# Output projection of a hybrid RG-LRU / gated-linear-attention step with tokens as rows, from operands split into high and low parts

## What was changed

The output projection now has the merged tokens as the stationary operand and rows of w_out as the moving one, so its result has tokens on partitions and channels along the free axis. For the 128 prompt tokens both operands are split (ScalarE makes the high parts, GpSimd the low parts of weight tiles 0 and 1, VectorE all other low parts), and three float32r products per 128 input channels give 512, 256 and 256 output columns in turn. The 8 sample tokens are done in float32 in the four quadrants of 32 partitions, 256 output channels in each. The low part of weight tile 2 is made by VectorE ahead of the last tile of "ya" (`out_a(7)`), those of tiles 3 to 7 among the gated sums of "yb". ScalarE's Square sums along the row as it goes, the final norm has one number per row, and its gain comes as a whole matrix by DMA, as does the residual with tokens as rows. The y outputs are three transfers where they were two. Some semaphores are merged, and a few buffers move, without other effect on the order.

```diff
@@ -141,6 +142,11 @@
         rstd = take("rstd", [P, TOK], F32)
         vvs = at("vvs", [P, DV], F32, 9 * 4096)
         ktTs = at("ktTs", [P, DK], F32, 9 * 4096 + 1024)
+        xres = at("xres", [P, YW], F32, 5 * 4096)
+        yf = at("yf", [P, YW], F32, 5 * 4096 + 4 * YW)
+        fng = at("fng", [P, YW + P], F32, 5 * 4096 + 8 * YW)
+        same_row = fng[:, YW:YW + P]
+        assert 12 * YW + 4 * P <= 4 * 4096
         pads = at("pads", [P, 512], F32, 9 * 4096 + 1536)
         atts = pads[:, 2 * P:3 * P].rearrange("p (h n) -> p h n", n=QUAD)
         ktbs = pads[:, 3 * P:4 * P].rearrange("p (h n) -> p h n", n=QUAD)
...
@@ -190,18 +198,17 @@
-        vv = xf[:, 0:2, 512:1024]
+        def wo_hi(k):
+            return xa[:, k, 0:D]
...
@@ -258,6 +268,14 @@
         osq = at("osq", [P, HEADS * DV], F32, o_gla + 4096)
         oos = at("oos", [P, DV], F32, o_gla + 8192)
         osqs = at("osqs", [P, DV], F32, o_gla + 12288)
+        lows = (at("lows0", [P, 3, D], F32R, o_xn), at("lows1", [P, 5, D], F32R, o_gla))
+        assert o_xn + 3 * 4096 <= o_x and 5 * 4096 <= top[0] - o_gla
+
+        def wo_lo(k):
+            return lows[0][:, k, :] if k < 3 else lows[1][:, k - 3, :]
+
+        def ysq(n, width):
+            return xf[:, 12 + n, 512:512 + width]
         assert 16384 <= top[0] - o_gla
 
 
...
@@ -293,30 +311,33 @@
+        def wo_raw(k):
+            return tile_at(N_WO + k).rearrange("p a b -> p (a b)")
...
@@ -378,7 +399,10 @@
-                src = t["w_values"][m - N_V] if N_V <= m < N_YA else t["w_tiles"][source_of(m)]
+                if N_V <= m < N_YA:
+                    src = t["w_values"][m - N_V]
+                else:
+                    src = t["w_out_rows"][m - N_WO] if m >= N_WO else t["w_tiles"][source_of(m)]
...
@@ -443,20 +467,19 @@
             sp.wait_ge(s["job_done"], N_YA)
-            sp.dma_start(xres[:, :, :], t["x_own"]).then_inc(s["xres_in"], 16)
+            sp.dma_start(xres[:, :], t["x_residual"]).then_inc(s["xres_in"], 16)
+            sp.dma_start(fng[:, :], t["final_norm"]).then_inc(s["xres_in"], 16)
             for m in range(N_YB, N_TILES):
                 load(m)
             sp.wait_ge(s["kv_ok"], HEADS)
             sp.dma_start(out["gla_prompt"], st[:, :, :]).then_inc(s["outs"], 16)
             sp.wait_ge(s["kvs_ok"], HEADS)
             sp.dma_start(out["gla_sample"], st0[:, :, :]).then_inc(s["outs"], 16)
-            for g in range(2):
-                sp.wait_ge(s["yn_ok"], g + 1)
-                if g == 1:
-                    sp.wait_ge(s["yn_last"], 1)
-                tiles = slice(4 * g, 4 * g + 4)
-                sp.dma_start(out["y"][:, tiles], yf[:, tiles, :]).then_inc(s["outs"], 16)
-            sp.wait_ge(s["outs"], 16 * 5)
+            sp.wait_ge(s["yn_ok"], 1)
+            sp.dma_start(out["y_sample"], yf[:, D:YW]).then_inc(s["outs"], 16)
+            sp.wait_ge(s["yn_ok"], 2)
+            sp.dma_start(out["y"][:, 512:D], yf[:, 512:D]).then_inc(s["outs"], 16)
+            sp.wait_ge(s["outs"], 16 * 6)
 
 
...
@@ -509,15 +532,9 @@
 
-            for i in range(1, KT - 1):
-                pool.wait_ge(s["ysq_ok"], i + 1)
-                if i > 1:
-                    pool.wait_ge(s["ysum_ok"], i - 1)
-                pool.tensor_tensor(ysq[:, 0, :], ysq[:, 0, :], ysq[:, i, :], ALU.add).then_inc(s["ysum_ok"], 1)
-            pool.wait_ge(s["yg_ok"], KT)
-            pool.wait_ge(s["yrs_ok"], 1)
-            pool.tensor_tensor(yf[:, KT - 2:KT, :], yf[:, KT - 2:KT, :], yrs[:, :].rearrange("p (o n) -> p o n", o=1).to_broadcast([P, 2, OWN]),
-                               ALU.mult).then_inc(s["yn_last"], 1)
+            for k in range(2):
+                pool.wait_ge(s["wo_hi"], k + 1)
+                pool.tensor_tensor(wo_lo(k), wo_raw(k), wo_hi(k).bitcast(F32), ALU.subtract).then_inc(s["wo_lo"], 1)
 
 
...
@@ -879,17 +896,28 @@
                 own_product(N_YB + i, y_bank(i), 0, zgs)
-            for i in range(KT):
-                if i < 4:
-                    pe.wait_ge(s["yb_ok"], i + 5)
-                else:
-                    pe.wait_ge(s["y_ok"], i - 3)
-                own_product(N_WO + i, y_bank(i), 0, mg, lambda k: (s["mg_ok"], k + 1))
+            def rows_out(bank, cols, first=False):
+
+                for k in range(KT):
+                    if first:
+                        pe.wait_ge(s["wo_lo"], k + 1)
+                        pe.wait_ge(s["mg_lo"], k + 1)
+                    ins = product(ps[:, bank, 0:cols.stop - cols.start], mgh[:, k, 0:CHUNK], mgl[:, k, 0:CHUNK], wo_hi(k)[:, cols], wo_lo(k)[:, cols],
+                                  k == 0, k == KT - 1)
+                ins.then_inc(s["y_done"], 1)
+
             pe.wait_ge(s["kvs_ok"], HEADS)
-            pe.wait_ge(s["ysum_ok"], KT - 2)
-            pe.matmul(ps[:, 4, 0:OWN], ones[:, :], ysq[:, 0, :], start=True, stop=False)
-            pe.wait_ge(s["ysq_ok"], KT)
-            pe.matmul(ps[:, 4, 0:OWN], ones[:, :], ysq[:, KT - 1, :], start=False, stop=True).then_inc(s["yms_done"], 1)
+            rows_out(2, slice(0, 512), True)
+            for k in range(KT):
+                for g in range(NQ):
+                    ins = pe.matmul(ps[QUAD * g:QUAD * g + SLEN, 3, 0:DV], mg[:, k, CHUNK:OWN], wo_raw(k)[:, DV * g:DV * (g + 1)],
+                                    start=k == 0, stop=k == KT - 1)
+            ins.then_inc(s["y_done"], 1)
+            rows_out(4, slice(512, 768))
+            pe.wait_ge(s["ysq_ok"], 1 + NQ)
+            pe.wait_ge(s["yb_ok"], KT)
+            pe.matmul(ps[:, 6, 0:1], same_row, ysum[:, 3:4], start=True, stop=True).then_inc(s["yms_done"], 1)
+            rows_out(5, slice(768, 1024))
 
 
...
@@ -1226,13 +1254,50 @@
             act.activation(oos[:, :], ps[:, 2, 0:DV], ACT.Copy, scale=onrm[:, HEADS:HEADS + 1]).then_inc(s["on_ok"], 1)
-            for i in range(KT):
-                act.wait_ge(s["y_ok"], i + 1)
-                act.activation(ysq[:, i, :], yf[:, i, :], ACT.Square).then_inc(s["ysq_ok"], 1)
-                act.wait_ge(s["ysq_ok"], i + 1)
-                act.activation(yf[:, i, :], yf[:, i, :], ACT.Copy, scale=vec[:, i, R_FNG:R_FNG + 1]).then_inc(s["yg_ok"], 1)
+
+            def out_hi(k):
+                act.wait_ge(*landed(N_WO + k))
+                act.activation(wo_hi(k), wo_raw(k), ACT.Copy).then_inc(s["wo_hi"], 1)
+
+            def merged_hi(i):
+                act.wait_ge(s["mg_ok"], i + 1)
+                act.activation(mgh[:, i, :], mg[:, i, :], ACT.Copy).then_inc(s["mg_hi"], 1)
+
+            def square_rows(n, cols, rows=slice(0, P)):
+
+                act.activation(ysq(n, cols.stop - cols.start)[rows], yf[rows, cols], ACT.Square, accum_out=ysum[rows, n:n + 1]).then_inc(s["ysq_ok"], 1)
+
+            for k in range(5):
+                out_hi(k)
+            merged_hi(0)
+            merged_hi(1)
+            out_hi(5)
+            out_hi(6)
+            merged_hi(2)
+            merged_hi(3)
+            out_hi(7)
+            for i in range(4, KT):
+                merged_hi(i)
+            act.wait_ge(s["y_ok"], 1)
+            square_rows(0, slice(0, 512))
+            act.wait_ge(s["y_ok"], 2)
+            act.wait_ge(s["ysum_ok"], 1)
+            for g in range(NQ):
+                square_rows(3, slice(D, YW), slice(QUAD * g, QUAD * g + SLEN))
             act.wait_ge(s["yms_done"], 1)
-            act.activation(yrs[:, :], ps[:, 4, 0:OWN], ACT.Sqrt, scale=1.0 / D, bias=eps[:, :]).then_inc(s["yrms_ok"], 1)
+            act.activation(ysum[:, 4:5], ps[:, 6, 0:1], ACT.Sqrt, scale=1.0 / D, bias=eps[:, :]).then_inc(s["yrms_ok"], 1)
+            act.wait_ge(s["y_ok"], 3)
+            square_rows(1, slice(512, 768))
+            act.wait_ge(s["y_ok"], 4)
+            square_rows(2, slice(768, D))
+            act.wait_ge(s["ysq_ok"], 3 + NQ)
+            act.wait_ge(s["ysum_ok"], 3)
+            act.activation(ysum[:, 6:7], ysum[:, 2:3], ACT.Sqrt, scale=1.0 / D, bias=ysum[:, 5:6]).then_inc(s["yrms_ok"], 1)
+            act.wait_ge(s["yrs_ok"], 2)
+            act.wait_ge(s["yg_ok"], 1)
+            act.activation(yf[:, 0:512], yf[:, 0:512], ACT.Copy, scale=ysum[:, 7:8]).then_inc(s["yn_first"], 1)
+            act.wait_ge(s["yn_first"], 1)
+            act.dma_start(out["y"][:, 0:512], yf[:, 0:512]).then_inc(s["outs"], 16)
 
 
...
@@ -1692,6 +1757,17 @@
             dve.tensor_tensor(v, v, ps[:, 5, 0:2 * P].rearrange("p (d h n) -> p d h n", d=2, n=QUAD)[:, :, :, 0:SLEN], ALU.mult).then_inc(s["og_ok"], 1)
+
+            def out_lo(k):
+                dve.wait_ge(s["wo_hi"], k + 1)
+                dve.wait_ge(s["wo_lo"], k)
+                dve.tensor_tensor(wo_lo(k), wo_raw(k), wo_hi(k).bitcast(F32), ALU.subtract).then_inc(s["wo_lo"], 1)
+
+            def merged_lo(i):
+                dve.wait_ge(s["mg_hi"], i + 1)
+                dve.tensor_tensor(mgl[:, i, :], mg[:, i, :], mgh[:, i, :].bitcast(F32), ALU.subtract).then_inc(s["mg_lo"], 1)
+
+            out_lo(2)
             out_a(7)
```

(123 more changed lines are left out.)

2 lines of the change are left out of this document (1 added, 1 removed).

## What the kernel has to compute

```python
def rms_norm(x, g):
    y = x * lax.rsqrt(jnp.mean(x * x, axis=-1, keepdims=True) + EPS)
    return y * g

def mixer_layer(x, ...):
    ...
    y_a = jnp.einsum('btw,wd->btd', h * jax.nn.silu(z_lru), w_lru_o)      # "ya"
    ...
    y_b = jnp.einsum('btv,vd->btd', o * jax.nn.silu(z_gla), w_gla_o)      # "yb"
    g_a, g_b = jnp.split(jax.nn.sigmoid(gate_logits + b_merge), 2, axis=-1)
    merged = g_a * y_a + g_b * y_b
    return x + jnp.einsum('btd,de->bte', merged, w_out), ...              # the output projection

y_prompt, y_sample = rms_norm(xp, final_norm_g), rms_norm(xs, final_norm_g)
```

## Baseline

| what | us |
|---|---|
| median of 3 runs (range) | 387.6 (387.21 to 387.68) |
| the profiled execution's own time | 389.01 |
| its span on the slowest core (4) | 387.2 |
| spans of all cores | 383.8 to 387.2 |
| busy in the span: PE / DVE / ACT / POOL | 372.9 / 262.7 / 204.5 / 81.3 |
| 340 to 380 us of the span: PE busy | 39.9 |
| mean busy share of the 16 DMA engines, 330 to 340 and 340 to 350 us | 0.98 and 1.01 |

### Its profile

How to read it: one execution, slowest core, us unless ns; L and a number is a source line. 1 busy time by engine, 2 the same in 40 slices (tenths; PEclk the granted TensorE clock), 3 DMA queues, 4 the chain that set the end, 5 groups by cost and what they waited for, 6 DMA issues and landing times.

```text
span 387.2 us, 6531 instructions; the slowest of 8 cores (383.8 to 387.2 us)
## 1 busy us (share of the span) xinstructions
PE 372.9 (96%) x2669; PEld 350.9 (91%) x2669; DVE 262.7 (68%) x431; ACT 204.5 (53%) x262; POOL 81.3 (21%) x51
## 2 busy tenths in 40 slices
PE   6799999999999999999999999999999999999992
PEld 6689999999999999999999999987887788899992
DVE  4878487567948657857749678999998655264213
ACT  3794672269681289672299533787543434200031
POOL 0000032310650200731102710499000002000021
PEclk9899999999999999999999999999999999999998
DMA  7993336024317004225103045384352920998401
GB/s 173 314 321 121 110 119 222 18 92 178 108 22 264 28 28 178 108 70 218 54 30 149 2 118 223 108 211 149 110 191 67 309 118 2 263 374 253 146 2 58
DMA packets 20670, 54.50 MB, mean 141 GB/s; under 512 B 2368, under 2 KB 7360, under 8 KB 20640
## 3 DMA queue, kind: packets, MB, share of 16 engines
q1 hardware_dynamic: 20640, 54.08, 43.2%
HBM read 52.44 MB, written 1.64 MB: 140 GB/s over the span
## 4 chain that ended last, share of the span: by engine, by line
PE 72%; ACT 11%; POOL 5%; DVE 5%; issue 3%; DMA 3%; SPq 0%; DVEq 0%; ACTq 0%; POOLq 0%
PE ps L558 22%; PE ps L526 15%; PE ps L528 14%; PE ps L527 14%; POOL xa L488 3%; POOL rowhl L492 3%; DMA raw<-in_w_tiles 3%; PE ps L610 2%; DVE ti L1427 2%; ACT tr L1013 1%; ACT whi L908 1%; ACT xcs L996 1%; PE ps L797 1%; ACT L1006 1%; ACT L1036 1%
## 5 line engine op out<-in xcount | busy, mean ns | idle before, releaser
L526 PE MATMUL ps<-xa,whi 128*128 128x344 f32 x288 | 93.5, 325 | 0.0
L527 PE MATMUL ps<-xa,whi 128*128 128x344 f32 x288 | 92.2, 320 | 0.0
L528 PE MATMUL ps<-xa,wlo 128*128 128x344 f32 x288 | 92.2, 320 | 0.0
L558 PE MATMUL ps<-xn,raw 128*128 128x136 f32 x512 | 62.1, 279 | 0.0
L558 PEld LDWEIGHTS ps<-xn,raw 128*128 128x128 f32 x512 | 61.2, 190 | 0.1
L526 PEld LDWEIGHTS ps<-xa,whi 128*128 128x128 f32 x288 | 54.4, 189 | 1.9 <-issue 0.6
L527 PEld LDWEIGHTS ps<-xa,whi 128*128 128x128 f32 x288 | 54.4, 189 | 0.5 <-issue 0.2
L528 PEld LDWEIGHTS ps<-xa,wlo 128*128 128x128 f32 x288 | 54.4, 189 | 0.0
L468 POOL TENSOR_TENSOR wlo<-raw,whi 128x1024 fp32r<-128x1024 f32 x10 | 26.6, 2657 | 114.9 <-ACT whi L908 114.9
L1388 DVE SCALAR_TENSOR_TENSOR xc<-xbuf,vec,xc 128x1024 f32<-128x1024 f32 (+1 forms) x48 | 34.8, 794 | 0.0
L1410 DVE SCALAR_TENSOR_TENSOR tr<-asq_early,tr 128x1032 f32<-128x1032 f32 x6 | 7.4, 1234 | 22.8 <-ACT asq_early L1032 22.8
(11 more groups left out here) (261 smaller groups left out, 762.6 us busy)
## 6 DMA issues: line engine op xcount, KB each, us to landing
raw<-in_w_tiles SPq DMA_DIRECT2D x58, 512.0 KB, 5.8
lraw<-in_w_tiles SPq DMA_DIRECT2D x14, 512.0 KB, 10.4
xraw<-in_x_prefix SPq DMA_DIRECT2D x8, 448.0 KB, 12.2
rowraw<-in_x_rows SPq DMA_DIRECT2D x14, 256.0 KB, 3.6
raw<-in_w_values SPq DMA_DIRECT2D x5, 512.0 KB, 5.0
lraw<-in_w_values SPq DMA_DIRECT2D x3, 512.0 KB, 5.6
graw<-in_w_gates SPq DMA_DIRECT2D x8, 128.0 KB, 3.1
xraw<-in_x_own SPq DMA_DIRECT2D x1, 544.0 KB, 6.6
```

What stands on the lines that cost most here:

```text
L526: pe.matmul(dst, wh, mh, start=first, stop=False, skip_group_check=skip)
L527: pe.matmul(dst, wh, ml, start=False, stop=False, skip_group_check=skip)
L528: return pe.matmul(dst, wl, mh, start=False, stop=last, skip_group_check=skip)
L558: ins = pe.matmul(ps[:, bank, c0:c0 + OWN], w[:, k, :], operand[:, k, :], start=k == 0, stop=k == KT - 1)
```

## Expected

The prediction took TensorE to set the end, with a new standstill waiting on VectorE, and summed 387.6 + 0.4 (output projection) - 2.2 (tail) + 4.4 (standstill) + 0.4 (clock) = 390.6 us, range 387.0 to 393.5.

## On the chip

The edit cost 2.3% of the run time.

| | before | the change |
|---|---|---|
| median, us | 387.6 | 396.48 (5 runs, 395.62 to 397.67) |
| ratio to before | | 1.0226, 95% interval 1.0204 to 1.0248 |
| profiled execution, us | 389.01 | 397.67 |
| its span on the slowest core, us | 387.2 (core 4) | 395.9 (core 6) |
| spans of all cores, us | 383.8 to 387.2 | 388.5 to 395.9 |

The chips of the experiments further down held the granted clock of some cores at 0.81 in many executions, whatever the kernel; times given there are of executions without such a disturbed die, and where a kernel has none, its trace is read core by core and its time is not used.

What follows compares the result with a forecast made beforehand.

Steps and rivals of the forecast that it cites:

- The gap: Ahead of the second "yb" tile, TensorE stands still until 355.3 to 357 us, waiting for VectorE's "ya" sum: +4.4 us.
- The landing: Output weight tile 0, issued at about 340.7, lands 7.1 us later; larger residual and gain matrix add 0.5 to 2 us.
- The clock: After TensorE's standstill at the second "yb" tile, it may resume at a lower granted clock for a moment: +0.4 us.
- The output projection: TensorE's split products, samples and wait for squares take 15.3 us against eight tiles' 14.9: +0.4 us.
- The float32r products: In the output projection, 24 products of 512 and 48 of 256 columns make about 11.1 us.
- the samples: In the output projection, the samples' products in quadrants take an estimated 3.5 us.
- The wait for the samples' squares with the small sum product: In the output projection, waiting for the samples' squares ahead of the small sum product takes an estimated 0.7 us.
- The norm's tail: After the last product, residual add, square, root, reciprocal and scaling take some 2.1 us against 4.3: -2.2 us.
- The way to the other side: Tile 0 and GpSimd ready when VectorE gets there: stall 1 us or less, shorter tail wins, about 386.5 us.

## Afterwards

### Why the prediction was wrong

The forecast was 390.6 us, slower by 3.0; the change took 396.5, slower by 8.9, and outside the range that was given. The direction and the mechanism were right: TensorE stands still because VectorE waits for a landing. The sizes were not: the gap came out 3.0 us longer than forecast, the low clock behind it 2.0 us dearer and the output projection 1.2 us dearer.

**The main cause of the outcome** is one instruction's place in VectorE's program. The low part of output weight tile 2 stands ahead of the last "ya" sum and waits for a tile that is still landing and for two subtractions on GpSimd; that sum frees the PSUM bank that TensorE needs for its second "yb" tile. TensorE stood idle for 7.4 us on the slowest core and then ran at a granted clock of 0.50 for a while, 2.4 us more. These 9.8 us and -1.1 us of all other pieces together make the 8.7 us between the slowest cores' spans. With only VectorE's low parts of weight tiles 2 to 7 moved later (only tile 2's had stood ahead of that sum) the gap was gone on all cores. On one chip the kernel took 388.4 to 390.4 us where the change took 398.5 and 399.5 and the kernel before 386.6 to 388.9; part of this difference is the clock, as six cores of the change were at 0.81 behind the gap, and on the two that were not the spans went from 390.1 and 393.7 us to 384.4 and 385.6.

**The gap: forecast 4.4, measured 7.4. This is the step that failed most, and in it the landing.** It was a sum of a landing, a high part, two GpSimd operations of 2.46 us, one VectorE operation of 1.22 and the "ya" sum, and all of these but the first came as forecast (1.06, 4.65 for the two, 1.23 and 0.29). The landing was taken as 7.1 us, from the core that was slowest before, plus 0.5 to 2 us for the larger residual and the gain matrix, 0.8 MB more (the 4.4 itself has 0 to 1.7 us for them). It took 10.9 us on the slowest core. Two errors are in it. First, in the trace of before the same tile took 5.3 to 8.7 us, depending on the core, and a kernel whose cores each wait for their own landing ends with the latest of eight: in the change the gap was 3.2 us on core 2 and 7.2 on core 6 of one execution, with spans of 388.5 and 395.9. Before the change the span hardly hung on it, as no product waited for the tile. Second, the bytes were priced too low: against the trace of before the landing took 1.9 us longer as a mean of the eight cores and 2.2 us longer on the latest, and at the 350 GB/s of the rows 0.8 MB are 2.3 us, an estimate. The first error makes 1.6 us of the missing 3.0, the second about 1.3. With the residual and the gain behind the weight tiles, and nothing else changed, the high part of tile 0 began 4.0 to 6.2 us after the issue and not 6.9 to 10.9, and the gap shrank to at most 2.5 us.

**The clock: forecast 0.4, measured 2.4.** The step was there with too small a price. Every core of the change fell to about 0.50 in or behind its gap, also the one with 3.2 us; with the residual and the gain behind the weight tiles, gaps of 0.25 to 1.65 us had none of it. Between these it went either way: the clock fell behind gaps of 1.71 and 1.97 us (on cores that stood at 0.81) and of 2.02 and 2.48 us, and did not behind 2.05 and 2.34 us, so the length of the gap alone doesn't settle it. On the slowest core a tile that takes 1.87 us took 3.79, and the next six 0.5 us more than theirs. The Trainium skill, "TensorE: Matmul & The Clock Gate", section "What's actually happening", tells of a gate that halves TensorE's clock to 1.2 GHz after idleness; the trace agrees, with 0.50 in the records and the doubled time of that tile.

**The output projection: forecast +0.4, measured +1.6.** The float32r products were put at 11.1 us and took about 11.8, since each group's first products come slower than the steady 0.23 us for 512 columns; the samples were put at 3.5 us and took 3.6. The wait for the samples' squares with the small sum product was put at 0.7 us and took 1.35: after the samples' products come four residual adds of 8 rows, 1.7 us in all, and four squares at 0.53 us each, of which 0.19 us is a separate record in which ScalarE reads out its sum. In those 3.9 us TensorE had 3.0 us of products to do.

**The norm's tail: forecast -2.2, measured -2.0.** From the start of the last residual add to the issue of the last output it is 2.3 us where it was 4.3. This step was right, and without a gap its gain of 2.0 us pays for the 1.6 us. No run shows more than that: without the gap the kernel was as fast as the one before, and not faster.

**The way to the other side** was that tile 0 and GpSimd are ready by the time VectorE comes there, and so 386.5 us. It came about when VectorE's low parts were moved later and the residual and the gain behind the weight tiles: no gap, 386.8 us (a single time) on a chip where the kernel before took 386.6 to 388.9. With the low parts later alone the output projection still took up to 18.7 us on cores at full clock and not 16.7, since ScalarE's program has the high parts of five weight tiles, and so their landings, in front of the first high part of the merged tokens.

Was it GpSimd? With VectorE making the first two low parts as well, the gap was still up to 5.5 us; cores with about equal landing differ by 0.6 to 2.3 us. So its slowness adds to the gap, and the landing makes it. And exchanging just the two lines, so that the last "ya" sum comes first, brought the gap back three tiles later, up to 2.0 us, ahead of the product that needs the bank of the first gated sum.

What stays open: why the granted clock fell to 0.81 at about 354 us, with the low parts later, on cores that were at 1.00 in the kernel before. It was so on two chips and on one of them not in the profiled execution of a later measurement, where the change itself had it on six cores. With the residual and the gain late as well, two cores of one profiled execution showed it and none of another.

### What to carry to other kernels

Ahead of work that frees a PSUM bank or a buffer for the engine that sets the time, an in-order engine should have nothing that waits for a transfer: a 1.2 us preparation for later cost 9.8 us there, because it inherited the wait for its operand. Put such preparation behind the last bank-freeing step that may still be needed while the transfer is under way, and count how many banks ahead the reader is. When a landing comes onto the critical path, read it on every core and take the latest, ask what new bytes stand ahead of it in the queue, and add what the clock costs behind the gap.

### What the runs showed of the hardware that was not expected

**A VectorE add of 0.30 us took 2.33 us beside GpSimd.** In the kernel with the low parts later, core 1, timeline:

```profile
349.61 0.29 DVE L1779 SCALAR_TENSOR_TENSOR mg<-own,ps 128x136 f32<-128x136 f32 x1 [0.44 <-PE ps L575]
349.75 4.75 POOL L537 TENSOR_TENSOR lows<-lraw,xa 128x1024 fp32r<-128x1024 f32 x2 [23.36 <-ACT xa L1260]
...
349.94 2.33 DVE L1781 TENSOR_TENSOR mg<-mg,xf 128x136 f32<-128x136 f32 x1
...
352.20 0.28 DVE L1779 SCALAR_TENSOR_TENSOR mg<-own,ps 128x136 f32<-128x136 f32 x1
352.52 2.14 DVE L1781 TENSOR_TENSOR mg<-mg,xf 128x136 f32<-128x136 f32 x1
```

The add with both operands in SBUF (L1781) lasts as long as what is left of GpSimd's current subtraction; the one that reads PSUM (L1779) keeps its 0.28 us in the midst of it. The Trainium skill, "SBUF — State Buffer", section "Who interferes with whom", says that a VectorE instruction with two SBUF inputs contends with a GpSimd instruction that reads SBUF, that the loser blocks for the whole instruction, and that one with at most one SBUF input, outside the two-port modes, doesn't contend; the trace agrees, with 2.33 and 2.14 us against 0.28. In the change itself none of this shows, because VectorE stood still during these subtractions.

**A third reading of the granted clock.** Besides 1.00 and 0.50 the records show stretches of 0.81, with TensorE busy throughout: the 64 records of the samples' products take 4.36 us at 0.81 and 3.61 at 1.00. The Trainium skill, "TensorE: Matmul & The Clock Gate", section "Seeing it yourself", has a peak-current limiter that takes a whole die to 13/16 of the clock. The number agrees with 0.81; the extent doesn't always, since in the first profiled execution with the low parts later cores 4 and 5 stood at 0.81 from before 340 us on while cores 6 and 7 of the same die were at 1.00 until 352.

**Sums taken by ScalarE are not free.** Each square with a sum along the row has a second record of 0.18 to 0.19 us, whether the square is over 512 columns (0.63 us) or over 8 rows of 256 (0.41 us).
